# The last down product of a two-layer decoder, with the tokens standing and the weights moving

## The diff under test

In the last down product the tokens stand and the weights move. The 22 product tiles are kept as 128 tokens each, split into `d_hi` (ScalarE) and `d_lo` (GpSimd); the 22 weight chunks of this product are now laid out by row of `f_w_out` and split into `w_hi` and `w_lo` as in layer 0. For each chunk TensorE does 2 halves x 3 float32r matmuls that move 512 weight columns each, into two banks that stay open through the whole product. Before it, ScalarE packs the 128 tokens of `xT`, TensorE transposes them (8 transposes in bank 7, after `GU0 + 6` and `GU0 + 12`) and ScalarE keeps them as `x_tok`. At the end VectorE adds `x_tok` to each half, and each half is stored as 128 rows of 2 KB.

So that 128 tokens suffice, the four tail tokens are put ahead of the others from the first FFN on: the three that the core stores from its tail stand in front, and a residual add is now two VectorE instructions (4 columns and the rest). The convolution's two columns of history are no longer zeros but copied from the group's own end by GpSimd, times a parameter that is 0 on the last core. GU matmuls move 132 columns for 131, those of the first down product 260 for 258.

```diff
-W2 = W1 - 1
-F0 = 2
+MAIN = 2 * P
+TAIL = W - MAIN
 SHIFT = 3
+LEFT = TAIL + SHIFT
+WHOLE = slice(TAIL, TAIL + W)
+FRONT = slice(0, W)
+LATE = slice(TAIL + P, TAIL + W)
+LATE_FRONT = slice(P, P + W1)
 
 
 V0 = 0
...
-    product(GD0, KT, FT, 2)
+    product(GD0, KT, FT, KT)
...
+DOWN_CHUNK = FIRST_TILE[GD0] // PER
+
+
+def down_split(j):
+
+    return min(FT, max(0, j - 2 * FT + RING - 3))
 
 
 def split_index(c):
 
     if c < SPLIT:
         return c
+    if c >= DOWN_CHUNK:
+        return SPLIT + 2 + c - DOWN_CHUNK
     return SPLIT + c - VALUE_CHUNK if VALUE_CHUNK <= c < VALUE_CHUNK + 2 else None
 
 
@@ -137,6 +150,7 @@
 Q_BANKS = (2, 3, 0, 1, 2, 3, 0, 1)
 O_BANKS = (3, 2, 6)
...
+DOWN_BANKS = (7, GU_BANKS[2 * FT % 7])
...
-    if FD0 <= g < K0:
-        return W - F0
     if g >= GU0:
-        return W2
+        return W1
     return W if g < QG0 or VV0 <= g < O0 else W1
...
+        d_hi = sb("d_hi", [P, FT, P], F32R, big)
+        d_lo = sb("d_lo", [P, FT, P], F32R)
+        x_out = sb("x_out", [P, KT, P], F32)
+        x_tok = sb("x_tok", [P, D], F32)
+        out_sb = sb("out_sb", [P, D], F32)
...
-            for dt in range(KT):
-                sp.wait_ge(group_free, GD0 + dt + 1)
-                sp.dma_start(out_t[dt * P:(dt + 1) * P, :], xT[:, dt, Q0:Q0 + W2]).then_inc(stored, 16)
-            sp.wait_ge(stored, 16 * KT)
+            for n in range(2):
+                sp.wait_ge(out_done, n + 1)
+                half = slice(n * D // 2, (n + 1) * D // 2)
+                sp.dma_start(out[:, half], out_sb[:, half]).then_inc(stored, 16)
...
+                    nc.gpsimd.tensor_scalar(zb[:, j % 3, 0:2], zb[:, j % 3, width:width + 2],
+                                            par[:, COL_FOLLOWS:COL_FOLLOWS + 1], None,
+                                            ALU.mult).then_inc(history_put, 1)
                     if p >= 2:
                         pool.wait_ge(prod_done, p - 1)
+                    pool.wait_ge(history_put, layer * 2 * FT + j + 1)
...
+                    if layer and j >= 5 and j % 2:
+                        lower_d((j - 5) // 2)
+
+            def lower_d(n):
+
+                pool.wait_ge(c_hi_done, FT + n + 1)
+                nc.gpsimd.tensor_tensor(d_lo[:, n, :], ab[:, (FT + n) % 2, 0:P], d_hi[:, n, :].bitcast(F32),
+                                        ALU.subtract).then_inc(c_ready, 1)
...
-                    nc.scalar.activation(c_hi[:, n, 0:width], ab[:, p % 2, 0:width], ACT.Copy).then_inc(c_hi_done, 1)
+                    to, kept = (d_hi, P) if layer else (c_hi, W)
+                    nc.scalar.activation(to[:, n, :], ab[:, p % 2, 0:kept], ACT.Copy).then_inc(c_hi_done, 1)
 
                 for j in range(2 * FT + 2):
-                    if j < 2 * FT:
+                    if layer:
+                        if j == 2:
+                            pack_x()
+                        if j in (8, 14):
+                            keep_x(j // 14)
+                        split_down(down_split(j))
+                    elif j < 2 * FT:
                         split_to(split_goal(g0 + j))
                     if j % 2 == 1:
-                        if j >= 3 and layer == 0:
+                        if j >= 3:
                             upper_c((j - 3) // 2)
                         if j < 2 * FT:
                             silu(j - 1)
+
+            down = [0]
+
+            def split_down(n):
+
+                while down[0] < n:
+                    c = DOWN_CHUNK + down[0]
+                    act.wait_ge(landed[c % RING], 16 * (c // RING + 1))
+                    nc.scalar.activation(w_hi[:, c % RING, :], w_raw[:, c % RING, :], ACT.Copy).then_inc(hi_done, 1)
+                    down[0] += 1
+
+            def pack_x():
+
+                nc.scalar.activation(x_out[:, :, 0:SHIFT], xT[:, :, P:P + SHIFT], ACT.Copy)
+                nc.scalar.activation(x_out[:, :, SHIFT:], xT[:, :, P + LEFT:P + W1], ACT.Copy).then_inc(x_packed, 1)
+
+            def keep_x(n):
+
+                act.wait_ge(x_turned, n + 1)
+                nc.scalar.activation(x_tok[:, n * D // 2:(n + 1) * D // 2], banks[:, 7, :], ACT.Copy).then_inc(x_kept, 1)
 
             ffn(0, FU0, W)
             nc.scalar.preload_act_table_set("natural_log_exp_and_others")
@@ -827,7 +890,8 @@
             next_norm(O0, 3, 4, 1)
...
                     g = g0 + dt
                     dve.wait_ge(group_full, last_beside(g) + 1)
-                    width = cols.stop - cols.start
-                    nc.vector.tensor_tensor(xT[:, dt, cols], banks[:, bank_of(g), first_column(g):first_column(g) + width],
-                                            xT[:, dt, cols],
+                    bank = banks[:, bank_of(g), first_column(g):]
+                    nc.vector.tensor_tensor(xT[:, dt, tail:tail + TAIL], bank[:, tail_in:tail_in + TAIL],
+                                            xT[:, dt, tail_from:tail_from + TAIL], ALU.add)
+                    nc.vector.tensor_tensor(xT[:, dt, main:TAIL + MAIN], bank[:, main_in:main_in + TAIL + MAIN - main],
+                                            xT[:, dt, main:TAIL + MAIN],
                                             ALU.add).then_inc(group_free, 1)
...
-                    to = c_sb[:, n, :] if layer else ab[:, p % 2, :]
-                    nc.vector.tensor_tensor(to, sbuf[:, p % 2, 0:width], tb[:, (2 * n + 1) % 4, 0:width],
-                                            ALU.mult).then_inc(prod_done, 1)
+                    up = tb[:, (2 * n + 1) % 4, :]
+                    if layer:
+                        if n >= 2:
+                            dve.wait_ge(c_ready, p - 1)
+                        nc.vector.tensor_tensor(ab[:, p % 2, 0:SHIFT], sbuf[:, p % 2, 0:SHIFT], up[:, 0:SHIFT], ALU.mult)
+                        nc.vector.tensor_tensor(ab[:, p % 2, SHIFT:P], sbuf[:, p % 2, LEFT:W1], up[:, LEFT:W1],
+                                                ALU.mult).then_inc(prod_done, 1)
+                    else:
+                        nc.vector.tensor_tensor(ab[:, p % 2, :], sbuf[:, p % 2, :], up, ALU.mult).then_inc(prod_done, 1)
...
-                    if 2 <= j < 2 * FT:
+                    if layer:
+                        split_down(down_split(j) - 1)
+                    elif 2 <= j < 2 * FT:
...
-            add_out(O0, late, lambda dt: None)
-            ffn(1, GU0, W2)
-            add_out(GD0, slice(Q0, Q0 + W2), lambda dt: None)
+            add_out(O0, TAIL + P, 0, P, P, W, lambda dt: None)
+            ffn(1, GU0, W1)
+            split_down(FT)
+            for n in range(2):
+                dve.wait_ge(down_full, n + 1)
+                if n == 0:
+                    dve.wait_ge(x_kept, 2)
+                half = slice(n * D // 2, (n + 1) * D // 2)
+                nc.vector.tensor_tensor(out_sb[:, half], banks[:, DOWN_BANKS[n], :], x_tok[:, half],
+                                        ALU.add).then_inc(out_done, 1)
...
-            stream(len(TILES))
+
+            def turn_x(n):
+
+                need(x_packed, 1)
+                need(r_done, 4)
+                need(x_kept, n)
+                for dt in range(4 * n, 4 * n + 4):
+                    mm = nc.tensor.transpose(banks[:, 7, dt % 4 * P:(dt % 4 + 1) * P], x_out[:, dt, :], ident[:, :])
+                mm.then_inc(x_turned, 1)
+
+            after(GU0 + 6)
+            turn_x(0)
+            after(GU0 + 12)
+            turn_x(1)
+            after(GD0 - 1)
+            need(x_kept, 2)
+            need(group_free, GD0 - 7 + 1)
+            for k in range(FT):
+                c = DOWN_CHUNK + k
+                need(lower_dve, split_count(c, 0))
+                need(c_ready, FT + k + 1)
+                first, last = k == 0, k == FT - 1
+                for n in range(2):
+                    half = slice(n * D // 2, (n + 1) * D // 2)
+                    to = banks[:, DOWN_BANKS[n], :]
+                    nc.tensor.matmul(to, d_hi[:, k, :], w_hi[:, c % RING, half], start=first, stop=False)
+                    nc.tensor.matmul(to, d_lo[:, k, :], w_hi[:, c % RING, half], start=False, stop=False)
+                    mm = nc.tensor.matmul(to, d_hi[:, k, :], w_lo[:, c % RING, half], start=False, stop=last)
+                    if last:
+                        mm.then_inc(down_full, 1)
+                if not last:
+                    mm.then_inc(chunk_used, 1)
 
```

More of the change, by code:

```diff
@@ L206, with build @@
 COL_SLOPE_T = COL_SINK_T + 1
-N_PARAM = (COL_SLOPE_T + 8) // 8 * 8
+COL_FOLLOWS = COL_SLOPE_T + 1
+N_PARAM = (COL_FOLLOWS + 8) // 8 * 8
 ARENA = 212800
-def build(nc, w_stream, head_in, x_t, conv, w_s, b_s, dist_in, dist_t_in, out_t):
+def build(nc, w_stream, head_in, x_t, conv, w_s, b_s, dist_in, dist_t_in, out):
     ctx = ExitStack()
@@ L237, in build @@
         w_hi = sb("w_hi", [P, RING, PER * P], F32R)
-        par = sb("par", [P, N_PARAM + KT * W], F32)
+        par = sb("par", [P, N_PARAM + KT * (TAIL + W)], F32)
         xT = par[:, N_PARAM:].rearrange("p (k t) -> p k t", k=KT)
```

(91 more changed lines are left out.)

## What the kernel has to compute

```python
def conv_ffn(x, g_norm, w_in, conv_w, conv_b, w_out):
    h = rms_norm(x, g_norm)
    hu = causal_depthwise_conv(h @ w_in, conv_w, conv_b)      # width 3
    gate, up = jnp.split(hu, 2, axis=-1)
    return (jax.nn.silu(gate) * up) @ w_out                   # (1024, 2816) @ (2816, 1024)

def reference(x, ...):                                        # x: (1, 1024, 1024) float32
    x = x + chunked_sgu(x, ...)                               # layer 0: gated token mixing in chunks of 128
    x = x + conv_ffn(x, ...)
    k_band, v_band = shared_kv(x, ...)
    x = x + swa_sink_attention(x, k_band, v_band, ...)        # layer 1: window of 128, 16 heads
    return x + conv_ffn(x, ...)
```

## Baseline

| what | value |
|---|---|
| time, median of 2 runs | 474.55 us (473.59 to 475.5) |
| profiled execution | 475.26 us, span of its slowest core 473.2 us |
| spans of the eight cores | 469.6 to 473.2 us |
| busy: PE, DVE, ACT, POOL | 461.1, 302.4, 195.3, 128.5 us |
| granted TensorE clock | 0.993 to 1.0 on each core (of 2.4 GHz) |

### Its profile

The page is one execution under the profiler, slowest core; times in us unless marked ns, Lnnn a source line. Parts: engine busy times, 40 slices in busy tenths (PEclk is TensorE's granted clock), DMA queues, the critical chain, the costliest instruction groups (busy, mean ns, idle before and its releaser), DMA issues. The chain is left out here.

```text
span 473.2 us, 9736 instructions; the slowest of 8 cores (469.6 to 473.2 us)
## 1 busy us (share of the span) xinstructions
PE 461.1 (97%) x3932; PEld 453.5 (96%) x3932; DVE 302.4 (64%) x652; ACT 195.3 (41%) x402; POOL 128.5 (27%) x160
## 2 busy tenths in 40 slices
PE   6999999999999999999999999989999999999997
PEld 6899999999999999999999999878899999999997
DVE  2975998669999999999844324673015655654000
ACT  4867757553554444444645235645242010010000
POOL 0524111224444444444011020223023323331000
PEclk9999999999999999999999999998999999999999
DMA  7999846656565666666666555651568999999920
GB/s 195 321 276 323 268 146 177 192 158 178 181 197 188 176 187 179 181 181 178 198 183 189 180 179 148 176 169 46 159 202 242 296 286 287 301 301 303 285 87 17
DMA packets 28268, 96.03 MB, mean 203 GB/s; under 512 B 3136, under 2 KB 5056, under 8 KB 28224
## 3 DMA queue, kind: packets, MB, share of 16 engines
q1 hardware_dynamic: 27936, 95.12, 66.9%
q10 hardware_dynamic: 288, 0.30, 0.4%
HBM read 94.87 MB, written 0.54 MB: 202 GB/s over the span
## 5 line engine op out<-in xcount | busy, mean ns | idle before, releaser
L1279 PE MATMUL banks<-h_hi,w_hi 128*128 128x260 f32 x512 | 146.6, 286 | 4.4 <-DVE w_lo L924 3.4
L1281 PE MATMUL banks<-h_hi,w_lo 128*128 128x260 f32 x512 | 144.5, 282 | 0.0
L1280 PE MATMUL banks<-h_lo,w_hi 128*128 128x260 f32 x512 | 144.5, 282 | 0.0
L851 DVE TENSOR_TENSOR w_lo<-w_raw,w_hi 128x1024 fp32r<-128x1024 f32 (+1 forms) x95 | 115.8, 1239 | 19.5 <-ACT w_hi L549 19.4
L488 POOL TENSOR_SCALAR tb<-zb,par 128x260 f32<-128x260 f32 (+1 forms) x88 | 83.5, 950 | 120.5 <-DVE zb L1061 116.6
L1279 PEld LDWEIGHTS banks<-h_hi,w_hi 128*128 128x128 f32 x512 | 96.3, 188 | 4.9 <-issue 3.6
L1284 PE MATMUL banks<-hq,w_raw 128*128 128x131 f32 (+1 forms) x832 | 96.9, 277 | 0.0
L1280 PEld LDWEIGHTS banks<-h_lo,w_hi 128*128 128x128 f32 x512 | 96.4, 188 | 0.0
L1281 PEld LDWEIGHTS banks<-h_hi,w_lo 128*128 128x128 f32 x512 | 96.3, 188 | 0.0
L1284 PEld LDWEIGHTS banks<-hq,w_raw 128*128 128x128 f32 x832 | 94.2, 190 | 0.7
L549 ACT ACTIVATE w_hi<-w_raw 128x1024 fp32r<-128x1024 f32 (+1 forms) x95 | 92.1, 1015 | 2.2 <-DMA w_raw<-w_stream 2.2
(11 more groups left out here) (158 smaller groups left out, 492.8 us busy)
## 6 DMA issues: line engine op xcount, KB each, us to landing
w_raw<-w_stream SPq DMA_DIRECT2D x175, 512.0 KB, 4.4
par<-x_t SPq DMA_DIRECT2D x3, 260.0 KB, 11.0
out_t<-par SPq DMA_DIRECT2D x8, 65.5 KB, 2.9
ws<-w_s SPq DMA_DIRECT2D x1, 512.0 KB, 20.6
bs<-b_s SPq DMA_DIRECT2D x1, 512.0 KB, 22.0
w_raw<-w_stream SPq DMA_DIRECT2D x2, 128.0 KB, 6.9
w_raw<-w_stream SPq DMA_DIRECT2D x1, 256.0 KB, 7.7
par<-conv SPq DMA_DIRECT2D x1, 240.0 KB, 19.7
```

Source lines behind the costliest of these rows:

```text
L851: nc.vector.tensor_tensor(w_lo[:, s, part], w_raw[:, s, part], w_hi[:, s, part].bitcast(F32), ALU.subtract).then_inc(lower_dve, 1)
L1279: nc.tensor.matmul(to, hi, m_hi, start=first, stop=False)
L1280: nc.tensor.matmul(to, hi, m_lo, start=False, stop=False)
L1281: mm = nc.tensor.matmul(to, lo, m_hi, start=False, stop=last)
```

## A guess before measuring

The prediction took TensorE to bound the kernel throughout the second FFN's products. From 474.55 us it took 10.1 off for the last down product and added 3.5 before and after it, giving 467.9 us, range 464.8 to 471.5 us.

## On the chip

Faster: a run takes 1.1% less time than it did.

| | median | lowest to highest | runs |
|---|---|---|---|
| before, on the same chip | 475.0 us | 473.59 to 476.63 | 10 |
| after | 469.81 us | 468.43 to 471.94 | 11 |

The ratio is 0.9889 (95% interval 0.987 to 0.9908), 5.3 us less; the medians differ by 5.2. The profiled execution has spans of 464.2 to 467.7 us on its eight cores.

The account below looks back on a forecast made before the run.

Parts of the forecast that it names:

- TensorE bounds the kernel where the change acts: Second FFN's gate, up and down products: TensorE busy in every microsecond at 2.4 GHz, everything else running beside it.
- The product would take 29.8 us instead of 39.9: Last down product: 132 matmuls of 512 columns at an estimated 225 ns each, 29.8 us in all, 10.1 us removed.
- About 2.3 us added ahead of the product: TensorE's path before the last down product: wider matmuls about 1 us, eight transposes about 1, second residual-add instructions about 0.3.
- 1.2 us more at the end: After the last matmul's start: last add of 512 columns and last store of 256 KB instead of 65 KB, together 1.2 us more.
- The splits hide: Last down product: VectorE's splits ready at about 455 us, transfers ended at about 452, before TensorE wants the last chunk at 459.
- The strongest case against: Last down product: VectorE and transfers fall further behind, TensorE waits for `w_lo` by chunk, all 10 us given back, 478 us.

## Afterwards

### Why the prediction was right, and which of its terms was off

The main cause of the 5.3 us: TensorE bounds the end of the kernel, and the last down product takes it 31.0 us instead of 39.6. That needs both halves of the change. The old form moved 131 token columns past standing weights in float32, the new one moves 512 weight columns past standing tokens in float32r. With the tokens standing and 512 weight columns moving but float32 kept, the product took 37.8 us and the kernel was 0.22% slower than before (475.21 us); with the split into float32r but the weights standing and 132 columns moving, the product took 59.0 us and the kernel was 20.8 us slower (495.62 us). Three float32r matmuls of 512 columns are 3 x 234.9 = 705 ns, the float32 work on the same operands, two records in the trace, 2 x 429 = 858 ns; on 132 columns each float32r matmul still takes 111.7 ns, so three cost 335 ns against the 225 ns of two float32 records.

Point by point:

- TensorE bounds the kernel where the change acts: right. It had no idle time in the product before or after.
- The product would take 29.8 us instead of 39.9, 10.1 less: right in mechanism, 1.5 us too optimistic (8.6 less). The old product is 39.6 us (39.5 to its last start and 0.11 for one more record), which is 0.3 of it. The rest is the price of a 512-column matmul, the term that was mis-sized. The forecast took the 119.5 ns measured for 258 columns as 107.5 ns at 2.4 columns a nanosecond plus 12 ns for each matmul, whatever its length, and so 225 ns for 512. Measured are 234.9 ns. From 258 to 512 columns the time rises by 115.4 ns, 0.454 ns a column, and only about 2.5 ns stay per matmul: nearly all the surplus belongs to the columns. One row at one length couldn't tell a fixed part from a slope.
- About 2.3 us added ahead of the product (1 for wider matmuls, 1 for transposes, 0.3 for the second instruction of the residual adds): the sum came out, 2.2 us on cores at full clock, but partly by luck, as two errors cancel. The transposes and their packing are 0.9 us (81.5 us instead of 80.6 from the attention's output product to the last product when only they are added). The wider matmuls are 0.6 us: 0.3 in the first down product and 0.3 in the gate and up groups of layer 1. The residual adds show nothing: in each of the stretches that hold them TensorE comes at most 0.02 us later. In their place stand 0.8 us that the forecast had no term for, in layer 0 ahead of the first down product. With the old product put back and all the rest of the change kept, the kernel took 475.80 us for 474.26 before: these 1.4 us of the trace (0.6 and 0.8; 1.1 by the ratio of the timed runs) belong to the rearrangement of the tokens.
- 1.2 us more at the end: it was 0.9 from the last start to the end of the span (3.6 instead of 2.7 us): 0.1 for the longer matmul, 0.4 for the last add (0.69 us for 512 columns, 0.29 before) and 0.4 for the last store. The 256 KB store landed 2.1 us after its issue, the old last one of 65.5 KB 1.7 us.
- The splits hide: right, and shown. The product started no later with splits than without (80.5 and 80.6 us after the attention's output product), the closest split was ready 3.7 us before its use and the last one 6.6 us. When the product began, 17 of the 22 splits were still unfinished, where 12 were forecast; even so the last was ready 23 us into the product, where 24 were forecast. The transfers ended at 453.2 us, 20 us into the product, where 21 were forecast at 305 GB/s. That rate was not their limit at the time: in the gate and up groups TensorE freed a slot every 1.8 us, which is 290 GB/s, and the transfers kept that pace. But when slots came free every 1.41 us (372 GB/s), they first went on at 300 GB/s, and the median time from issue to landing rose from 5.9 to 7.1 us.
- The strongest case against, TensorE waiting for `w_lo` chunk by chunk: it didn't come, VectorE being nearly full from 420 to 457 us but ahead of its use all the time.

Together: -10.1 + 3.5 = -6.6 us was forecast and -5.3 us measured. On the traces of cores at full clock it is -8.6 for the product, +2.2 ahead of it and +0.7 behind it, the last matmul counted with the product, about -5.6 in all.

What stays open: the 0.8 us in layer 0. The first gate and up group of that layer is read out of its bank 36.5 us after the start of the token mixing's output product (its first `y_hi` matmul) in both kernels, so the time is lost inside the 1056 matmuls of these groups, 0.7 to 0.8 ns each, though their shape did not change. It is no noise and no wait that varies: from that start to the first down product all eight cores of the kernel before take 151.20 us, and all eight of the changed kernel 151.95, and so do all eight cores of each of the four other kernels with the tokens rearranged. Leaving out the history copies did not bring it back. The rearrangement also makes the tile that holds parameters and `xT` at least 32 columns longer, which can move the tiles behind it; whether that matters was not tried.

### What to carry to other kernels

Splitting a float32 product into three float32r matmuls paid only with a long moving side: with 512 columns three cost 18% less than float32 (705 against 858 ns), with 132 they cost half as much again (335 against 225 ns), and each brings a weight load of its own. When few tokens meet a large weight matrix, let the tokens stand and the weights move and split both, since here either half alone made the kernel slower, and check that the splits fit into the idle time of the other engines. Before counting a matmul of a new length, read the spacing at two lengths, so that what is fixed and what grows with the columns can be told apart.

### What the runs showed of the hardware

- Short matmuls, each with its own load of 128 columns, follow one another every 112 ns or so, whatever the form of the numbers: float32 records of 131 and of 132 columns both fill 39.5 us with 352 (112.5 ns), float32r ones of 132 columns take 111.7 ns. The Trainium skill, in "TensorE: Matmul & The Clock Gate", section "LDWEIGHTS (loading the stationary operand)", puts a load at its columns divided by 1.2, an estimate of 107 ns for 128; the measured spacing is 4 to 6 ns above it. That the load sets this spacing fits, but no run here tests it.
- Float32r costs 0.454 ns a column between 258 and 512 columns, at a granted clock of 1.00, and it does so beside idle engines too. These are consecutive matmuls of the changed kernel's slowest core (start us, duration us), 5 us after VectorE's last split:

```profile
461.77 0.40 PE L1659 MATMUL banks<-w_hi,d_lo 128*128 128x512 f32 x1
462.00 0.39 PE L1660 MATMUL banks<-w_lo,d_hi 128*128 128x512 f32 x1
...
462.24 0.39 PE L1658 MATMUL banks<-w_hi,d_hi 128*128 128x512 f32 x1
...
462.47 0.40 PE L1659 MATMUL banks<-w_hi,d_lo 128*128 128x512 f32 x1
```

  They start 0.23 to 0.24 us apart, as at 433 us. A float32 record of 512 columns took 429 ns. If it is two passes, which no run here shows, that is 0.42 ns a column, one column in each cycle of 2.4 GHz. The Trainium skill, in "TensorE: Matmul & The Clock Gate", section "Back-to-back issue gap", gives N/2.4 + 2.5 ns for an isolated matmul at full clock, 216 ns for 512 columns. Half a float32 record agrees (215 ns), the float32r matmul at 234.9 ns does not, and the measurement decides. Why float32r is 8% slower a column was not tried.
- The weight stream reached 426 GB/s on one core for a microsecond, and 357 to 395 beside it, where it had run at 287 to 300 from 400 to 441 us with its share of busy time at 0.93 to 0.98. A DMA share near 1 is thus no proof that the transfers are at their highest rate. What let them go faster is open: the rate rose some 14 us after slots had begun to come free faster, in the last microseconds of the stream, on the core whose stream ended last by its own time (453.2 us; the others 450.1 to 452.7), so that other cores' streams may have ended by then.
- GpSimd took 683 ns on the mean for a copy of two columns, 289 ns at least and 1517 at most; 88 of them fill 60.1 us. The 44 in layer 0 did not delay TensorE: without them the first down product came at the same time within 0.01 us.
